# Two-layer streaming encoder on one core: the remaining blocks of h are turned by VectorE, ScalarE and GpSimd instead of TensorE, and the second down stage gets another order

**Profile.** How to read it: one execution, slowest core, us unless ns; L and a number is a source line. 1 busy time by engine, 2 the same in 40 slices (tenths; PEclk the granted TensorE clock), 3 DMA queues, 4 the chain that set the end, 5 groups by cost and what they waited for, 6 DMA issues and landing times.

```text
span 1630.3 us, 20456 instructions
## 1 busy us (share of the span) xinstructions
PE 1620.1 (99%) x7366; PEld 1334.1 (82%) x7366; DVE 1457.0 (89%) x1619; ACT 1233.7 (76%) x1785; POOL 170.8 (10%) x214
## 2 busy tenths in 40 slices
PE   9999999999999999999999999999999999999997
PEld 8888888888888888888777888888888888888886
DVE  7899999999999999867776969999999999899877
ACT  7688888888867866886665567888888887686663
POOL 1111111111110101002010001111111111010100
PEclk9999999999999999999999999999999999999999
DMA  8578888888887888656344566888888888788883
GB/s 301 199 192 247 244 242 245 245 245 246 243 249 217 227 265 216 234 182 205 129 136 149 187 215 156 244 244 241 244 240 244 248 238 254 253 217 274 205 234 130
DMA packets 114013, 363.76 MB, mean 223 GB/s; under 512 B 11124, under 2 KB 11252, under 8 KB 113784
## 3 DMA queue, kind: packets, MB, share of 16 engines
q1 hardware_dynamic: 90576, 287.98, 49.4%
q0 software_dynamic: 23040, 73.41, 25.6%
q10 hardware_dynamic: 296, 1.06, 0.2%
HBM read 360.31 MB, written 2.10 MB: 222 GB/s over the span
## 4 chain that ended last, share of the span: by engine, by line
PE 96%; DVE 2%; DMA 1%; ACT 0%; issue 0%; SPq 0%; ACTq 0%; DVEq 0%; POOLq 0%
PE acc L1951 9%; PE acc L1952 9%; PE acc L1953 9%; PE acc L1930 7%; PE acc L1932 7%; PE acc L1928 7%; PE acc L1800 6%; PE acc L1802 6%; PE acc L1801 6%; PE acc L2043 5%; PE acc L2044 5%; PE acc L2045 5%; PE acc L2028 4%; PE acc L2029 4%; PE acc L2030 4%; PE acc L2095 1%
## 5 line engine op out<-in xcount | busy, mean ns | idle before, releaser
L854 ACT ACTIVATE w_hi<-raw 128x1024 fp32r<-128x1024 f32 (+1 forms) x500 | 491.1, 1006 | 103.9 <-PE acc L1932 53.9
L1393 DVE TENSOR_TENSOR w_lo<-raw,w_hi 128x1024 fp32r<-128x1024 f32 (+1 forms) x460 | 507.1, 1147 | 12.4 <-ACT w_hi L854 10.4
L929 ACT ACTIVATE w_hi<-raw 128x1024 fp32r<-128x1024 f32 x236 | 248.6, 1060 | 123.7 <-PE acc L2045 79.9
L1555 DVE TENSOR_TENSOR w_lo<-raw,w_hi 128x1024 fp32r<-128x1024 f32 x236 | 281.7, 1219 | 35.1 <-ACT w_hi L929 30.9
L2249 POOL DMA_DIRECT2D raw<-w_up_in x120 | 104.6, 872 | 829.6 <-DVE w_lo L1390 503.1
L1928 PE MATMUL acc<-w_hi,xT_hi 128*128 128x512 f32 x480 | 186.7, 389 | 0.0
L1930 PE MATMUL acc<-w_lo,xT_hi 128*128 128x512 f32 x480 | 186.7, 389 | 0.0
L1932 PE MATMUL acc<-w_hi,xT_lo 128*128 128x512 f32 x480 | 186.7, 389 | 0.0
L2043 PE MATMUL acc<-w_hi,hT_hi 128*128 128x512 f32 x376 | 146.5, 390 | 1.7 <-DVE w_lo L1555 1.7
L2044 PE MATMUL acc<-w_lo,hT_hi 128*128 128x512 f32 x376 | 146.3, 389 | 0.0
L2045 PE MATMUL acc<-w_hi,hT_lo 128*128 128x512 f32 x376 | 146.3, 389 | 0.0
(11 more groups left out here) (223 smaller groups left out, 3194.3 us busy)
## 6 DMA issues: line engine op xcount, KB each, us to landing
raw<-w_gate_in SPq DMA_DIRECT2D x160, 512.0 KB, 6.4
raw<-w_down_in SPq DMA_DIRECT2D x156, 512.0 KB, 5.1
raw<-w_up_in SPq DMA_DIRECT2D x100, 512.0 KB, 6.1
raw<-w_up_in POOLq DMA_DIRECT2D x80, 512.0 KB, 7.6
raw<-w_down_in POOLq DMA_DIRECT2D x40, 512.0 KB, 7.1
raw<-w_q_in SPq DMA_DIRECT2D x16, 1024.0 KB, 5.1
raw<-w_o_in SPq DMA_DIRECT2D x16, 1024.0 KB, 5.1
raw<-w_up_in POOLq DMA_DIRECT2D x40, 256.0 KB, 5.4
```

The lines of the kernel that those rows point to most:

```text
L854: nc.scalar.activation(w_hi[:, (before + n) % RING, 0:src.shape[-1]], src, ACT.Copy, scale=-1.0 if form == "B11" else 1.0).then_inc(hi_rea ...
L929: nc.scalar.activation(w_hi[:, LAP_DOWN[l].ring(n), :], down_half(unit.piece), ACT.Copy).then_inc(hi_ready, 1)
L1393: nc.vector.tensor_tensor(lo, src, hi, ALU.subtract).then_inc(unit_ready, 1)
L1555: nc.vector.tensor_tensor(w_lo[:, LAP_DOWN[l].ring(n), :], down_half(unit.piece), w_hi[:, LAP_DOWN[l].ring(n), :].bitcast(F32), ALU.subtra ...
```

**Timings so far.**

- median of three runs: 1633.36 us (1633.04 to 1633.49)
- the profiled execution's own time: 1632.12 us
- its span, first to last instruction: 1630.3 us
- TensorE products busy: 1620.1 us, 99% of the span
- VectorE, ScalarE, GpSimd busy: 1457.0, 1233.7, 170.8 us (89%, 76%, 10%)
- granted TensorE clock: 0.999

**Computes.**

```
h = x                                              # 256 tokens x 2048, float32
h = h + (pool(rmsnorm(h)) @ pool_w + pool_b) * pool_scale
h = h + swiglu(rmsnorm(h), w_gate[0], w_up[0], w_down[0])      # 2048 -> 5632 -> 2048
k, v = rope(rmsnorm(h) @ w_kv)                     # one K/V for the second layer
q = rope(rmsnorm(h) @ w_q)
h = h + attention(q, k, v, sinks) @ w_o            # windows of 128 keys, 32 heads
h = h + swiglu(rmsnorm(h), w_gate[1], w_up[1], w_down[1])
out = rmsnorm(h)
```

**Change tried.** Block 3 behind the first down stage, and all four blocks behind the output projection, are turned like blocks 0 to 2 of the first down stage: two whole transposes on VectorE (h_turn, new), quarters moved by ScalarE (h_move). Of block 3 ScalarE moves the first half (four h_moves, eight moves) and GpSimd the second (last_moves, eight copies); x_hi_part of block 3 waits for both (xt_full, xt_rest). The three turns of h on TensorE go, as do their turn_hi and turn_lo, and the small transposes of the old h_turn. In the output projection ScalarE does two h_moves (four moves) behind each of four units in a row, for block 0 from unit 1 of block 2 on, for block 1 from unit 6 of block 2, for block 2 from unit 4 of block 3, and x_hi_part behind the fifth unit; VectorE does residual and both transposes behind one unit, (2, 0), (2, 4) and (3, 3). The semaphore counts FILL_ and TURNED follow. The second down stage gets another DOWN_ORDER and other places in DOWN_AT. The first down stage keeps its order.

```diff
-              ('a00111a10c00b1ta0c0u01tba1wtu1c0vavcut1buw0ct1vbvbuwwwv0011',
-               'aaa0ab1t01wuc1c0tt0b0cub1uv1c1atw0b0vucvt0bwuwv1vw000011111')]
+              ('00a1aaa1011ct00bcwu111tb1bu0wtvav0bt1wcb0cu0uct0w1vwvuv1001',
+               'aa0a0cct1atb1uw11vtb0c00a1tcuc0tuvw1vub0wbubvvw0w1000011111')]
...
-           {"gate_add": 0, "silu": 3, "up_add": 1, "up_out": 2, "root": 77, "quads": (5, 5),
...
-     "copy": (58, 112), "common": (58, 110), "out": (62, 63, 115), "squares": (87, 104, 116),
-     "gain": (114, 116, 116)}]
+           {"gate_add": 0, "silu": 1, "up_add": 0, "up_out": 1, "root": 105, "quads": (15, 17),
...
+     "copy": (57, 110), "common": (57, 110), "out": (61, 61, 115), "squares": (80, 90, 117),
+     "gain": (113, 114, 117)}]
...
             def x_hi_part(l, c, gain=None):
 
                 ac.wait_ge(xt_full, TURNED * l + c + 1)
+                if c == NBLK - 1:
+                    ac.wait_ge(xt_rest, l + 1)
...
+                    if first and l == 1 and i == 0:
+                        x_hi_part(1, 2, G_FFN1)
+                    if first and l == 1 and i in (3, 4):
+                        h_move(1, 3, 2 * (i - 3))
+                        h_move(1, 3, 2 * (i - 3) + 1)
                     if first and l == 1 and i == 5:
-                        turn_hi(FILL_O + 1, xT_hi, 12, G_FFN1)
+                        x_hi_part(1, 3, G_FFN1)
                         squares(JOB_O + 3, 3, BLK_O + 3)
...
                 round_hi(LAP_KV, i, tiles, off, G_KV, k0)
+                if i in (3, 4):
+                    h_move(0, 3, 2 * (i - 3))
+                    h_move(0, 3, 2 * (i - 3) + 1)
                 if i == 5:
-                    turn_hi(FILL_DOWN, xT_hi, 12)
+                    x_hi_part(0, 3)
                     squares(JOB_DOWN[0] + 3, 3, BLK_DOWN[0] + 3)
...
-                    c = {(2, 3): 0, (2, 6): 1}.get((b, i))
+                    c = {(2, 3): 0, (2, 7): 1, (3, 6): 2}.get((b, i))
                     if c is not None:
                         squares(JOB_O + c, c, BLK_O + c)
-                    c = {(2, 5): 0, (3, 5): 1}.get((b, i))
-                    if c is not None:
-                        x_hi_part(1, c, G_FFN1)
-                    if b == 3 and i == 7:
-                        turn_hi(FILL_O, xT_hi, 8, G_FFN1)
-                        squares(JOB_O + 2, 2, BLK_O + 2)
+                    for c, first in enumerate(((2, 1), (2, 6), (3, 4))):
+                        step = 8 * (b - first[0]) + i - first[1]
+                        if 0 <= step < 4:
+                            h_move(1, c, 2 * step)
+                            h_move(1, c, 2 * step + 1)
+                        if step == 4:
+                            x_hi_part(1, c, G_FFN1)
...
+            def h_turn(b, t):
+                nc.vector.transpose(h_quad[b][:, t, :], h[:, t, b * C:(b + 1) * C]).then_inc(h_turned[b], 1)
...
                         if i == 2:
                             residual_out((JOB_O + 3) % 2, 3, LAP_GU[1].units())
+                            ve.wait_ge(job_out, JOB_GU[1])
+                            for t in range(T):
+                                h_turn(3, t)
...
                 if i == 2:
                     scaled_residual_out((JOB_DOWN[0] + 3) % 2, 3, LAP_KV.units())
+                if i == 2:
+                    ve.wait_ge(job_out, JOB_KV)
+                    for t in range(T):
+                        h_turn(3, t)
...
-                    if b == 3 and i in (4, 7):
-                        x_lo_part(1, i // 6, G_FFN1)
...
-                    if i < 4:
-                        h_turn(1, b - 2, [i])
...
+                    if (b, i) in ((2, 6), (3, 3)):
+                        x_lo_part(1, b - 2, G_FFN1)
+                    c = {(2, 0): 0, (2, 4): 1, (3, 3): 2}.get((b, i))
+                    if c is not None:
+                        residual_out((JOB_O + c) % 2, c, (LAP_O.units(14), LAP_O.units(16), (LAP_O + 3).units())[c])
+                        ve.wait_ge(job_out, JOB_O + c + 1)
+                        for t in range(T):
+                            h_turn(c, t)
...
-                if u == 2:
-                    te.wait_ge(job_out, JOB_KV)
-                    turn(h[:, :, 3 * C:], FILL_DOWN)
...
-                    if b == 3 and u == 5:
-                        te.wait_ge(job_out, JOB_O + 3)
-                        turn(h[:, :, 2 * C:3 * C], FILL_O)
...
+            def last_moves(l):
+
+                gp.wait_ge(h_turned[3], T * (l + 1))
+                for pb in (2, 3):
+                    for q in range(4):
+                        src = h_quad[3][pb * QUAD:(pb + 1) * QUAD, :, :].rearrange("c t (k q r) -> c k t q r", k=4, q=4)
+                        dst = xT_f[q * QUAD:(q + 1) * QUAD, 12:16, :].rearrange("c k (t b r) -> c k t b r", t=T, b=4)
+                        last = nc.gpsimd.tensor_copy(dst[:, :, :, pb, :], src[:, :, :, q, :])
+                last.then_inc(xt_rest, 1)
...
             turn_sums(0)
             down_turn_sums(0)
+            last_moves(0)
             gp.wait_ge(job_out, JOB_KV + 1)
...
+            last_moves(1)
             turn_sums(1)
             down_turn_sums(1)
```

More of the change, by code:

```diff
@@ L297 @@
 FILL_POOL, HI_POOL = 0, 0
-FILL_DOWN, HI_DOWN = 4, 4
-FILL_G = 5
+FILL_G = 4
 FILL_Q = 3
-FILL_O, HI_O = FILL_G + GROUPS * FILL_Q, 5
-TURNED = 3
-TURNED_O = 2
+TURNED = 4
 QUAD = 32
@@ L369, in trunk @@
         last_quad = [at(f"last_quad{l}", [P, T, C], F32, o_xhi + 4 * (0, 12)[l] * S) for l in range(2)]
-        h_quad = [at(f"h_quad{b}", [P, T, C], F32, o_xhi + 4 * 4 * b * S) for b in range(NBLK - 1)]
+        h_quad = [at(f"h_quad{b}", [P, T, C], F32, o_xhi + 4 * 4 * b * S) for b in range(NBLK)]
         def d_home(l, n):
@@ L462, in trunk @@
         d_ready = sem("d_ready")
-        h_turned = [sem(f"h_turned{b}") for b in range(NBLK - 1)]
+        h_turned = [sem(f"h_turned{b}") for b in range(NBLK)]
+        xt_rest = sem("xt_rest")
         d_sum = sem("d_sum")
@@ L729, in quad_move, with h_move @@
                     last.then_inc(at_full, 1)
[L731 removed]
+            def h_move(l, b, n):
                 if n == 0:
[L734 removed]
+                    ac.wait_ge(h_turned[b], T * (l + 1))
                 pb = n // 2
@@ L740, in h_move @@
                     last = nc.scalar.activation(dst[:, :, :, pb, :], src[:, :, :, q, :], ACT.Copy)
-                if n == 7:
+                if n == (7 if b < NBLK - 1 else 3):
                     last.then_inc(xt_full, 1)
@@ L1195, in hblk_free @@
                 ve.wait_ge(h_stored, blk)
-            def h_turn(l, c, pbs):
-                for pb in pbs:
-                    src = h[pb * QUAD:(pb + 1) * QUAD, :, c * C:(c + 1) * C].rearrange("r t (k q c) -> r t k q c", k=4, q=4)
-                    for q in range(4):
-                        dst = xT_f[q * QUAD:(q + 1) * QUAD, 4 * c:4 * c + 4, :].rearrange(
-                            "c k (t b r) -> c t k b r", t=T, b=4)
-                        last = nc.vector.transpose(dst[:, :, :, pb, :], src[:, :, :, q, :])
-                    if pb == 3:
-                        last.then_inc(xt_full, 1)
+            def h_turn(b, t):
+                nc.vector.transpose(h_quad[b][:, t, :], h[:, t, b * C:(b + 1) * C]).then_inc(h_turned[b], 1)
             def x_lo_part(l, c, gain=None):
@@ L1448, in gate_up @@
                     split_lo(lap, i, tiles, off)
-                    if first and l == 1 and i == 0:
-                        turn_lo(HI_O, xT_lo, xT_hi, 8, G_FFN1)
+                    if first and l == 1 and i == 1:
+                        x_lo_part(1, 2, G_FFN1)
                     if first and l == 0:
@@ L1601, in down @@
                                     ve.wait_ge(unit_used, before + 1 + max(plan.set_end.get((p, m), 0) for p in range(2)))
-                                nc.vector.transpose(h_quad[b][:, t, :], h[:, t, b * C:(b + 1) * C]).then_inc(h_turned[b], 1)
+                                h_turn(b, t)
                         for b, when in enumerate(at["x_lo"]):
@@ L1964, in gate_up @@
                                 te.wait_ge(t_free[1], FILL_POOL + u // 2 + 1)
-                            elif u // 2 < TURNED_O:
+                            else:
                                 te.wait_ge(xt_lo, TURNED + u // 2 + 1)
-                            else:
-                                te.wait_ge(t_free[1], FILL_O + u // 2 - TURNED_O + 1)
                         product(lap, UD * m + u, xT_hi, xT_lo, k0, tiles, (JOB_GU[l] + m) % 2, u == 0, u == UD - 1)
-                        if first and m == 0 and u == 2:
-                            te.wait_ge(job_out, JOB_GU[l])
-                            turn([hblk, h[:, :, 3 * C:]][l], [FILL_POOL + 3, FILL_O + 1][l])
+                        if first and l == 0 and m == 0 and u == 2:
+                            te.wait_ge(job_out, JOB_GU[0])
+                            turn(hblk, FILL_POOL + 3)
             def down(l):
```

24 lines of the change are left out of this document (7 added, 17 removed).

**Outcome.** The edit hardly moved the run time (+0.14%).

The changed kernel takes 1636.61 us, the median of 20 runs (1634.16 to 1638.72); the kernel before, run 20 times beside it, 1634.35 (1631.37 to 1637.58). The ratio is 1.0014, its 95% interval 1.0008 to 1.0020: 2.3 us slower, between 1.3 and 3.3, which lies within the 0.2% that the prediction called no change. The predicted 1635.0 lies 1.6 us under the median; 1.0 of that is the kernel before, whose three runs shown had a median of 1633.36 and whose twenty have 1634.35.

A forecast was written before the change was run, and what follows sets the result against it. TensorE's queue of products plus its few waits was taken as the bound (busy 1620.1 of 1630.3 us); -2.8 - 2.2 + 5.7 + 0.9 = +1.6 us gave 1633.7 profiled, 1635.0 as a median, own range 1633 to 1638.

The forecast's parts named there:

- The turns: Three turns of h on TensorE go, 0.92 us each, nothing covering them: a gain of 2.8 us.
- The end wait: End of the second down stage: VectorE reaches the last split 3.9 us earlier, so TensorE's wait goes, gaining 2.2 us.
- The rest of the new order: Other steps of the second down stage's order: between no wait and one more of 2.2 us; taken as none.
- K/V block 3: First layer's block 3 in the K/V projection: new turning costs 0, covered by 1.2 us of lead.
- The lag: Output projection and gate: ScalarE's moves and VectorE's late transposes make TensorE 5.7 us late at the gate's unit 6.
- The slow products behind waits: TensorE's products run slower behind each wait, 0.15 us per wait, about six waits: 0.9 us of cost.
- GpSimd's accumulating loads: GpSimd's copies stand ahead of the second layer's accumulating loads, first wanted after the gate and up stage: cost 0.
- the first (ScalarE keeps up): Output projection and gate: four moves cost 1.4 us or less, lag under 1 us: -4.5, 1628.9. Chance 0.15.
- The second (GpSimd last from 0.69 us a copy): Block 3's x_hi waits for eight copies; at 1.03 us each, gate loses 2.7, K/V 1.1: +5.4, 1638.8. Chance 0.17.
- The third (a whole VectorE instruction ahead of each copy): Each GpSimd copy waits for a whole VectorE instruction, losing 6.3 and 4.7 us: +12.6, 1646. Chance 0.05.
- The fourth: New order of the second down stage keeps the end wait or opens another: +2.2 on the forecast, 1637.2. Chance 0.13.
- The rule of the Trainium skill: 128x128 transposes belong on TensorE where PSUM will do: turns would stay, sum would be the end wait alone, -2.2 us.

The follow-up runs named there:

- run 20: Not a label but a count, from "run 20 times": the unchanged kernel before, timed beside the changed kernel, median 1634.35 us.
- experiment 4: Changed kernel with GpSimd also doing 8 of the 16 moves of blocks 0 to 2 behind the output projection: 1630.74 us, ratio 0.9984 to the kernel before.
- experiment 6: Kernel of experiment 4 with the second down stage's first pair of output blocks back in old order and steps: 1630.29 us, ratio 0.9975 to the kernel before.
- experiment 5: Changed kernel with GpSimd doing 12 of the 16 moves of block 3 in both layers: 1642.23 us, ratio 1.0053 to the kernel before.
- Experiments 3: Changed kernel with VectorE's residual of block 2 and its two transposes two units earlier: 1631.93 us, ratio 0.9987 to the kernel before.
- experiment 7: Unchanged kernels profiled again: changed kernel once (1635.93 us, ratio 1.0016), kernel before twice (1.0005, 0.9996), experiment 6 twice (0.9963, 0.9970).
- experiment 1: Kernel before with only the new order of the second down stage: 1632.78 us, ratio 0.9994 to the kernel before.

**Why the prediction was right, and where it was not.**

The forecast was a time within 0.2% of before, reached by gains of 5.0 us against a loss of 6.6. Most of that is what the chip shows; part by part:

- **The turns**, 0.92 each: 0.93 in the K/V stage and 0.90 each of the two others (experiment 4). Right.
- **The end wait**, 2.2 us: 217.37 - 215.16 = 2.21 (experiment 6). Right, mechanism and size.
- **The rest of the new order**, bounded between nothing and 2.2 us and taken as nothing: this step failed. It opens a wait of 0.40 us and costs 0.7. Its steps at the start do not stand "at similar places": they were moved with the order, VectorE runs from 1401.26 to behind 1428.88 without a pause (before, it had one of 1.12 us ahead of 1418.32), and its split for that product is late. That the first pair's order and steps make this wait, and not the second pair's, is shown by experiment 6; which of those steps does it was not tried.
- **K/V block 3**, nothing: right, and close. The x_hi forecast for 726.3 came at 727.50, as the stage began 1.1 later than forecast (717.62 for 716.5). The lead of 1.2 us measures 1.06: in experiment 5 x_hi came 11.44 us behind the stage's start (729.55 - 718.11) instead of 9.88, 1.56 later, and cost 0.50.
- **The lag**, 5.7 us at the gate's unit 6: 5.56 on the timeline, and 89.97 - 84.32 = 5.65 by the stages. Each step of the chain was met: the rounding at 930.5 came at 930.68, ScalarE's stand to 937.0 ended at 937.14, the rounding of unit 7 at 945.6 came at 945.80, that of the gate's unit 6 at 967.1 came at 967.21. Experiments 3 and 4 confirm the causes: taking away the late residual leaves 1.1 us, taking away half the moves leaves none.
- **The slow products behind waits**, 0.9 us: this term was wrong. The lag is set by ScalarE's and VectorE's chain; when TensorE runs slowly behind one wait, the next wait is shorter by the same time. Only what follows the last wait is paid: 5.65 - 5.56 = 0.1. The prediction said that the lag is the latest of the late units and not their sum, and then summed this.
- **GpSimd's accumulating loads**, nothing: not settled. They are issued when they were, but the stretch that uses them is 1.7 us longer in the mean with the new turning (experiment 7), and chance is not excluded.

The sum was +1.6 and the three stages give +1.40: the two errors, 0.7 too little and 0.8 too much, nearly cancel. That is luck; the lag, the largest term, came out by its own chain. The measured 2.3 us are 0.9 more than the stages have. The interval, 1.3 to 3.3, lets the two agree; it also leaves room for a loss in the rest. Of the rivals, the first (ScalarE keeps up) falls with the five waits: four moves took 1.70. The second (GpSimd last from 0.69 us a copy) did not decide, at 0.66, and experiment 5 shows it deciding as described. The third (a whole VectorE instruction ahead of each copy) falls with the same 0.62 and 0.66. The fourth came true in a third of its size.

The rule of the Trainium skill (VectorE: DVE Perf Modes, Rules for kernel authors), to leave transposes of 128x128 to TensorE, would have kept the turns, at -2.2 us. Against the change as it stands the rule was right: the kernel of experiment 1, which keeps them, took 1.5 us less than before by its stages and the change 1.4 more. By its stages experiment 6 does better than the rule, by 2.7 us (4.94 - 2.2). That is a difference of parts: no kernel here keeps the turns with experiment 6's order, and what the sum turns may lose (experiment 7) would leave 1.0. So where TensorE is the bound, 0.9 us of it per block is dearer than 1.30 us of VectorE and the moves, if these fit in the lead.

**What to carry to other kernels.**

An engine that is 77% busy on average can still be the one that stops the bound engine: add up its instructions between two deadlines, in its own order, with what it waits for. When a helper step feeds another engine (here a residual and two transposes for ScalarE's moves), its place in the queue can cost more than its length: two units earlier gave back 4.5 us of 5.65. And where run-to-run scatter is as large as the effect, compare the stretch between two instructions that both kernels have: it repeated within 0.1 us where whole runs scattered by 4 to 6. Look at the rest as well, over all profiles: a loss there, as experiment 7 can't exclude, is in no stage's sum.

**What was not expected of the hardware.**

- A wait of 3.48 us cost TensorE 1.7 us more behind it, at a granted clock of 0.59 over 4 us. Behind waits of 1.22 us (938.27 in the changed kernel) and 1.73 us only some 0.15 us were lost: 2.63 us to the start of the eleventh product behind instead of 2.49, six in 1.51 instead of 1.36.
- GpSimd's copies and VectorE's work slow each other, mildly: eight copies beside three splits and an x_lo without a pause took 6.57 us instead of 5.27, and VectorE's timeline of experiment 4 has that x_lo with 2.22 where alone it took 1.67:

```profile
918.29 2.22 DVE L1157 SCALAR_TENSOR_TENSOR xT_lo<-xT_f,gains,xT_hi 128x256 fp32r<-128x256 f32 x4
920.43 1.42 DVE L1145 TENSOR_TENSOR w_lo<-raw,w_hi 128x1024 fp32r<-128x1024 f32 x1
```

The split behind it took 1.42 instead of 1.23. The Trainium skill (SBUF — State Buffer, SBUF: two separate sides) calls the shared port pair an exclusive lock for a whole instruction. That the two slow each other agrees; but an x_lo instruction grew by 0.14 us (0.55 / 4), less than one copy of 0.66, so no whole copy stood ahead of each.
- Each of the three stages repeats within 0.1 us wherever its code is the same, over 13 profiles, while the rest, with the accumulating loads of the sum turns in it, scatters over 5.8 us. In experiment 4 ScalarE waits 1.69 us for such a load (at 1384.81) and TensorE 1.30 us behind it (at 1387.18). What makes one load later than another was not tried.
